# x chunks held to the fifth weight slot, GpSimd's roots ahead of weight requests, keys and output tail in another order, gate waits by halves

## The chip, the cores and the metric

One Trainium2 chip; the kernel runs on 8 cores, four to a die. The metric is the device time of the slowest core in microseconds. Engines: PE (TensorE, matmul), ACT (ScalarE), DVE (VectorE), POOL (GpSimd), SP (SyncE); the weights are requested by POOL's queue, x, rows and states by SP's and ACT's.

## The reference, cut to what matters

```python
def _layer(x, mod, rope, S0f, S0b, g_norm, ...):
    hh = _rms(x, g_norm[0]) * (1 + mo(1)) + mo(0)
    x = x + 0.5 * mo(2) * _rms(_swiglu(hh, w_ffn1_in, w_ffn1_out), g_norm[1])
    hh = _rms(x, g_norm[2]) * (1 + mo(4)) + mo(3)
    y, Sf, Sb = _mixer(hh, rope, S0f, S0b, w_in, ...)
    x = x + mo(5) * _rms(y, g_norm[3])
    hh = _rms(x, g_norm[4]) * (1 + mo(7)) + mo(6)
    x = x + 0.5 * mo(8) * _rms(_swiglu(hh, w_ffn2_in, w_ffn2_out), g_norm[5])
```

`mod` is `silu(c) @ w_ada + b_ada`, 9 rows of 1024. The mixer projects `hh` to q, k, v, g, u, vs and two gates; q and k (4 heads of 128) are turned by rope for the sample sequences; a forward and a backward retention run over chunks of 128 tokens with a state of 128x256 per head; their sum is normalised, gated by silu(g) and multiplied by a weight, beside it a spatial gate `u * sp(vs)`; both, gated, go through `w_out`. Outputs: the tokens of both groups and the prompts' two final states. D_MODEL is 1024, D_FF 2816.

## The kernel before

Each core has 1536 tokens in 12 chunks of 128: chunks 0 to 7 are group G=0, chunks 8 to 11 group G=1. The stages are `ada0`/`ada` (the rows of `mod`), FFN1 (`hid`, `y`), the mixer and FFN2 (`hid` with L=2, `y`). `T(L,c)` turns the normalised chunk c into `hT` (PE transposes it, L598, ACT copies it, L813); before it `sq(L,c)` takes the sum of squares on ACT (L804), POOL makes the root from it (`rstd`: L1245, then L1248) and `pre(L,c)` scales and shifts on DVE (L1013, L1019). `post(L,c)` is the same behind a layer: square L827, root on POOL, L1038 and L1041 on DVE. A `hid(L,j,t)` is 16 matmuls, ACT's silu (L834) and a multiply on DVE (L1052).

The mixer's keys are made backwards: `K(G,c)` is 24 matmuls (keys and values of chunk c), ACT's copy of v (L840), DVE's work on k (rope L1059 to L1070 in G=0, a cast L1081 in G=1, then L1084); `UB(c)` is four matmuls that add chunk c to the backward state, DVE's state step (L1093) and ACT's cast of the state (L856). A state is written out by `S_out(n)`. While K(0,8..0) runs, chunks 8 to 11 of the mixer are still being normalised; while K(1,11..8) runs, so are FFN2's chunks 5 to 7 behind `W`, the product with `w_out`. The first `q` of G=1 starts behind the last backward state.

The five engines run five programs (`pe_prog`, `act_prog`, `dve_prog`, `pool_prog`, `sp_prog`), each generated by walking one hand-written list of steps, `order(on)` from L146; a step emits what its engine has of it. So within an engine everything runs in the list's order, and a wait holds all that stands behind it. `Marks` turns named events into semaphore waits. `Ring(8)` hands out the 8 PSUM banks in turn, each with what it must wait for (`take`, `take2`), or a bank by number (`give`). Weights come in 186 pieces of 512 KB through 12 slots: POOL's `weights()` is called at each step and requests every piece whose slot is freed by a step that PE's list has reached. `setup` of `sp_prog` loads x chunk 0 at the start, chunks 1 to 3 once the fourth weight slot has landed (L1313), chunks 4 to 7 once the fifth has.

In the mixer's loop of G=1, `g` is one of the products over tokens: `toks2` puts its two halves of 512 columns into two banks given by number, 2 and 3, and both halves wait for what both banks wait for: bank 2 for a silu on ACT, bank 3 for a `hid` multiply on DVE.

Of the kernel before, what the change touches and what calls it, by code (L numbers as in the profile page):

```python
# [146 lines left out]
def order(on):  # L147
# [77 lines left out]
    for G in range(2):
# [58 lines left out]
        if G == 0:  # L284
            for c in range(8):
                on("W", 0, c)
                if c >= 2:
# [45 lines left out]
def build_program():  # L333
# [21 lines left out]
    with es:  # L355
# [1216 lines left out]
```

## Time and profile before

| | us |
|---|---|
| median of 3 runs | 1289.35 (1289.06 to 1289.48) |
| the profiled execution | 1288.03 |
| its span, slowest core (5) | 1286.5 |
| spans of the 8 cores | 1282.2 to 1286.5 |
| PE busy on core 5 | 1209.8 (94%) |
| DVE, ACT, POOL busy | 564.0, 378.3, 223.9 |

The span runs from a core's first to its last instruction; the profiled execution's own time is 1.5 us above it. PE is busy for 94% of the span at a mean granted clock of 0.977, so what can change is the 6% in which PE waits and the stretches in which its clock is below full. The page's chain of waits puts 86% of the span on PE, 4% each on DMA and DVE.

### The profile page before, as it was taken

What the parts mean: (1) busy time and instruction counts of PE and PEld (TensorE: products, weight loads), DVE (VectorE), ACT (ScalarE), POOL (GpSimd) and SP (SyncE); (2) the same over time, 40 slices, a digit from 0 to 9 for tenths busy, and PEclk for the clock granted to TensorE, in tenths of its full rate; (3) what the DMA queues carried; (4) which work ended last, traced back from release to release, by engine and by line L of the source; (5) the groups of instructions that cost most, each with busy time, mean ns of one, the idle gap of its engine ahead of it and who ended that gap; (6) DMA issues with size and microseconds to landing.
All of it is one profiled execution on the core that took longest, in us unless ns stands there. A gap on an engine that the chain in (4) does not pass through costs nothing.

```text
span 1286.5 us, 17684 instructions; the slowest of 8 cores (1282.2 to 1286.5 us)
## 1 busy us (share of the span) xinstructions
PE 1209.8 (94%) x6321; PEld 577.9 (45%) x6321; DVE 564.0 (44%) x865; ACT 378.3 (29%) x557; POOL 223.9 (17%) x395
## 2 busy tenths in 40 slices
PE   5399999999999889999999978998999999999997
PEld 2244444444444444554444434454444444444443
DVE  3534122221453787987533485467435221121232
ACT  3333111111221534883211254362123211111111
POOL 2300111110112222332000241222112010000000
PEclk9599999999999998999999998999999999999999
DMA  9991799989236955049444559679976473331332
GB/s 156 219 201 27 115 169 172 169 142 194 85 117 155 209 114 125 17 78 194 73 83 66 123 157 197 130 126 158 176 131 149 89 124 51 56 56 52 116 115 98
DMA packets 44987, 160.17 MB, mean 125 GB/s; under 512 B 5779, under 2 KB 5979, under 8 KB 44894
## 3 DMA queue, kind: packets, MB, share of 16 engines
q0 software_dynamic: 27312, 97.66, 46.5%
q1 hardware_dynamic: 15862, 55.10, 14.3%
q10 hardware_dynamic: 1728, 6.29, 1.3%
q8 instruction: 52, 0.85, 0.3%
q14 instruction: 33, 0.27, 0.1%
HBM read 231.44 MB, written 25.24 MB: 200 GB/s over the span
## 4 chain that ended last, share of the span: by engine, by line
PE 86%; DMA 4%; DVE 4%; issue 2%; ACT 2%; POOL 1%; ACTq 0%; DVEq 0%; SPq 0%; POOLq 0%
PE ps L516 84%; DMA sb_U<-x_in 2%; DMA sb_W<-w_all 2%; PE ps L598 1%; DVE sb_Sb L1093 1%; DVE sb_t L1013 0%; PE ps L672 0%; ACT sb_Sfbf L870 0%; POOL sb_rst L1248 0%; PE ps L708 0%; DVE sb_t L1038 0%; POOL sb_rst L1245 0%; DVE sb_xn L1019 0%; POOL sb_W L1237 0%; ACT sb_U L856 0%
## 5 line engine op out<-in xcount | busy, mean ns | idle before, releaser
L516 PE MATMUL ps<-sb_hT,sb_W 128*128 128x512 bf16 x2688 | 596.6, 381 | 6.2 <-ACT sb_hT L813 6.2
L516 PEld LDWEIGHTS ps<-sb_hT,sb_W 128*128 128x128 bf16 x2688 | 261.8, 98 | 317.5 <-issue 13.6
L516 PE MATMUL ps<-sb_W,sb_U 128*128 128x512 bf16 (+1 forms) x1312 | 284.9, 378 | 15.9 <-DMA sb_W<-w_all 14.8
L1052 DVE TENSOR_TENSOR sb_U<-sb_tmp,ps 128x512 bf16<-128x512 f32 x132 | 90.6, 687 | 321.4 <-PE ps L516 302.7
L1237 POOL DMA_DIRECT2D sb_W<-w_all x186 | 100.6, 550 | 594.0 <-PE ps L516 571.0
L516 PEld LDWEIGHTS ps<-sb_W,sb_U 128*128 128x128 bf16 x1312 | 129.5, 99 | 165.1 <-issue 18.0
L516 PE MATMUL ps<-sb_W,sb_hT 128*128 128x512 bf16 x768 | 177.1, 386 | 13.9 <-DVE sb_Sb L1093 5.1
L834 ACT ACTIVATE sb_tmp<-ps 128x512 f32<-128x512 f32 x132 | 78.8, 597 | 330.3 <-PE ps L516 322.4
L516 PEld LDWEIGHTS ps<-sb_W,sb_hT 128*128 128x128 bf16 x768 | 74.5, 99 | 101.8 <-issue 21.3
L1038 DVE SCALAR_TENSOR_TENSOR sb_t<-ps,sb_rst,sb_RG 128x1024 f32<-128x1024 f32 x35 | 44.9, 1284 | 146.9 <-POOL sb_rst L1248 139.0
L827 ACT ACTIVATE sb_junk<-ps 128x1024 bf16<-128x1024 f32 x35 | 35.8, 1023 | 197.1 <-PE ps L516 197.1
L516 PE MATMUL ps<-sb_U,sb_W 128*128 128x512 bf16 x384 | 86.8, 379 | 0.6 <-DVE sb_W L1180 0.6
L1245 POOL TENSOR_SCALAR sb_rst<-sb_ssq 128x1 f32<-128x1 f32 x72 | 21.0, 292 | 345.4 <-ACT sb_junk L827 208.9
L913 ACT ACTIVATE sb_tmp<-ps 128x512 f32<-128x512 f32 x48 | 28.6, 597 | 126.3 <-PE ps L516 126.0
L516 PEld LDWEIGHTS ps<-sb_U,sb_W 128*128 128x128 bf16 x384 | 37.5, 98 | 46.2 <-issue 1.1
L1248 POOL TENSOR_TENSOR sb_rst<-sb_rst,sb_cols 128x1 f32<-128x1 f32 x72 | 50.9, 708 | 10.7 <-POOL sb_rst L1245 0.2
L813 ACT ACTIVATE sb_hT<-ps 128x1024 bf16<-128x1024 bf16 x36 | 36.7, 1018 | 41.8 <-PE ps L598 41.8
L1204 DVE TENSOR_TENSOR sb_tmp<-sb_tmp,ps 128x512 f32<-128x512 f32 x24 | 16.5, 687 | 67.3 <-PE ps L516 67.3
L1041 DVE TENSOR_TENSOR sb_xb<-sb_xb,sb_t 128x1024 f32<-128x1024 f32 x35 | 42.9, 1226 | 6.4 <-DVE sb_t L1038 6.4
L516 PE MATMUL ps<-sb_U 128*128 128x256 bf16 (+1 forms) x240 | 37.2, 264 | 3.6 <-DVE sb_Sa L1093 1.4
L598 PE MATMUL ps<-sb_identB,sb_xn 128*128 128x128 bf16 x288 | 23.6, 229 | 14.6 <-DVE sb_xn L1019 14.5
L1019 DVE TENSOR_TENSOR sb_xn<-sb_t,sb_RB 128x1024 bf16<-128x1024 f32 x28 | 34.3, 1226 | 4.3 <-DVE sb_t L1013 2.7
(141 smaller groups left out, 754.8 us busy)
## 6 DMA issues: line engine op xcount, KB each, us to landing
sb_W<-w_all POOLq DMA_DIRECT2D x186, 512.0 KB, 11.7
xs<-sb_xb SPq DMA_DIRECT2D x24, 512.0 KB, 2.9
sb_xb<-xs SPq DMA_DIRECT2D x24, 512.0 KB, 4.1
sb_U<-x_in SPq DMA_DIRECT2D x12, 512.0 KB, 23.8
sb_xb<-x_in SPq DMA_DIRECT2D x12, 512.0 KB, 5.3
y_out<-sb_xb SPq DMA_DIRECT2D x11, 512.0 KB, 2.9
sb_RG<-rows_s SPq DMA_DIRECT2D x7, 512.0 KB, 9.7
st_out<-sb_Sb ACTq DMA_DIRECT2D x6, 512.0 KB, 9.6
```

Of the source, the lines that this page charges most:

```text
L516: ins = pe.matmul(out, lhsT=lhsT, rhs=rhs, start=start, stop=stop)
L598: ins = pe.transpose(out=out[:, k * 128:(k + 1) * 128], in_=src[:, k * 128:(k + 1) * 128], identity=identB[:])
L813: a.activation(out=hT[:, :, cidx * 128:(cidx + 1) * 128], in_=src.rearrange("p (k q) -> p k q", q=128), func=AF.Copy).then_inc(*m.up("act_ ...
L827: a.activation(out=two(junk[:]), in_=pair(b), func=AF.Square, scale=1.0 / 32, accum_out=ssq[:, n:n + 1]).then_inc(*m.up("act_tile", ("post ...
L834: a.activation(out=tmp3[:, i, :], in_=ps[:, banks.at(("a_ps", L, j, t)), :], func=AF.Silu).then_inc(*m.up("act_tile", ("silu", L, j, t)))
L913: a.activation(out=tmp3[:, i, :], in_=ps[:, banks.at((f"g{nm}_ps", e, t)), :], func=AF.Sigmoid).then_inc(*m.up("act_tile", (f"sig_{nm}", e ...
L1019: v.tensor_tensor(out=xn[:, n % 2, :], in0=t1[:], in1=RB_(L, cidx)[:], op=ALU.add).then_inc(*m.up("dve_tile", ("xn", L, cidx)))
L1038: v.scalar_tensor_tensor(out=two(t1[:]), in0=pair(b), scalar=rst[:, n:n + 1], in1=two(RG[:]), op0=ALU.mult, op1=ALU.mult).then_inc(*m.up(" ...
L1041: v.tensor_tensor(out=x, in0=x, in1=t1[:], op=ALU.add).then_inc(*m.up("dve_tile", ("x", L, cidx)))
L1052: v.tensor_tensor(out=hidden[:, j, t * 512:(t + 1) * 512], in0=tmp3[:, i, :], in1=ps[:, banks.at(("b_ps", L, j, t)), :], op=ALU.mult).then ...
L1237: g.dma_start(out=Wt[i % NSLOT][:], in_=w_all[WIDX[key]]).then_inc(*m.up(f"w{i % NSLOT}", ("w", name), step=16))
L1248: g.tensor_tensor(out=col, in0=col, in1=half[:, 0:1], op=ALU.pow).then_inc(*m.up("pool_tile", done))
```

## The change

- SP's `setup`: chunks 1 to 7 of x all behind the fifth weight slot; the wait for the fourth is gone.
- Start: T(0,0) to T(0,3) stand without the squares of later chunks between them; `sq`/`pre` of chunk 4 come behind T(0,3), those of 5 to 7 behind the first three `hid`. DVE's and SP's part of `ada` is a step of its own, `row`, and rows 0 and 1 stand behind T(0,3).
- POOL's `weights()`: a piece is requested three steps later in the list than it was.
- Keys of G=0: `sq`/`pre` of chunks 9, 10, 11 one K/UB pair later. States 2 and 3 go into `xb[:, 1]` (before: `SS[1]`), with a semaphore of their own (`st_s3`), which changes what state 2, `vs` and one x load wait for.
- Output tail: hid(2,0,0) ahead of T(2,5), hid(2,1,0) ahead of T(2,7); before, both stood behind T(2,7), on either side of K(1,8) and UB(9).
- `toks2` with a given bank: each half waits for its own bank alone.

```diff
     for c in range(4):
-        on("pre", 0, c + 1)
+        if c < 3:
+            on("pre", 0, c + 1)
         on("T", 0, c)
         if c < 2:
             on("ada", c)
-        on("sq", 0, c + 4)
+    on("row", 0)
+    on("row", 1)
+    on("sq", 0, 4)
+    on("pre", 0, 4)
...
     on("K", 0, 7)
     on("post", 0, 11)
-    on("sq", 1, 9)
-    on("pre", 1, 9)
     on("T", 1, 8)
     on("K", 0, 6)
     on("UB", 7)
+    on("sq", 1, 9)
+    on("pre", 1, 9)
+    on("K", 0, 5)
+    on("UB", 6)
+    on("T", 1, 9)
     on("sq", 1, 10)
     on("pre", 1, 10)
-    on("T", 1, 9)
-    on("K", 0, 5)
-    on("UB", 6)
+    on("K", 0, 4)
+    on("UB", 5)
+    on("T", 1, 10)
...
             on("pre", 2, 6)
+            on("hid", 2, 0, 0)
             on("T", 2, 5)
             on("sq", 2, 7)
             on("pre", 2, 7)
...
             on("UB", 10)
+            on("hid", 2, 1, 0)
             on("T", 2, 7)
-            on("hid", 2, 0, 0)
             on("K", 1, 8)
             on("UB", 9)
-            on("hid", 2, 1, 0)
             on("UB", 8)
...
-            return xb[:, 0, :] if n < 2 else SS[(n // 2) % 2][:]
+            return xb[:, n // 2, :] if n < 4 else SS[(n // 2) % 2][:]
...
             def toks2(group, wname, cidx, last, *frees, at=None):
-                b, before = banks.take2(group, *frees) if at is None else banks.give(at, 2, group, *frees)
+                if at is None:
+                    b, before = banks.take2(group, *frees)
+                    free = [before, before]
+                else:
+                    free = [banks.give(at + 1, 1, group, *frees)[1]]
+                    b, before = banks.give(at, 1, group, *frees)
+                    free.insert(0, before)
                 for half in range(2):
-                    toks(group, b + half, before, wname + (half,), cidx, last, half == 1)
+                    toks(group, b + half, free[half], wname + (half,), cidx, last, half == 1)
...
-                        if slots.freed[names[i - NSLOT]] > at["stage"]:
+                        if slots.freed[names[i - NSLOT]] > at["stage"] - 3:
...
-                for w in m.need("sp", ("w", ("ada", 1, 3))):
-                    s.wait_ge(*w)
-                for i in range(1, 4):
-                    load_xst(i)
                 for w in m.need("sp", ("w", ("ada", 0, 0))):
                     s.wait_ge(*w)
-                for i in range(4, 8):
+                for i in range(1, 8):
                     load_xst(i)
```

ACT at the start, from the square of chunk 3 on (`sb_junk` is the square's, `sb_hT` the copy's, `sb_tmp3` silu's output; `ld_xst` is the landing of an x chunk). Before:

```order
L804 ACTIVATE sb_junk,sb_ssq<-sb_U 128x1024 [waits ld_xst3,act_tile]
L813 ACTIVATE sb_hT<-ps 128x8x128 [waits pe_sum]
L804 ACTIVATE sb_junk,sb_ssq<-sb_U 128x1024 [waits ld_xst4,act_tile]
L813 ACTIVATE sb_hT<-ps 128x8x128 [waits pe_sum]
L804 ACTIVATE sb_junk,sb_ssq<-sb_U 128x1024 [waits ld_xst5,act_tile]
L813 ACTIVATE sb_hT<-ps 128x8x128 [waits pe_sum]
L804 ACTIVATE sb_junk,sb_ssq<-sb_U 128x1024 [waits ld_xst6,act_tile]
L813 ACTIVATE sb_hT<-ps 128x8x128 [waits pe_sum]
```

After, where the lines stand 15 further down:

```order
L819 ACTIVATE sb_junk,sb_ssq<-sb_U 128x1024 [waits ld_xst3,act_tile]
L828 ACTIVATE sb_hT<-ps 128x8x128 [waits pe_sum] x4
L819 ACTIVATE sb_junk,sb_ssq<-sb_U 128x1024 [waits ld_xst4,act_tile]
L819 ACTIVATE sb_junk,sb_ssq<-sb_U 128x1024 [waits ld_xst5,act_tile]
L849 ACTIVATE sb_tmp3<-ps 128x512 [waits pe_sum]
L828 ACTIVATE sb_hT<-ps 128x8x128 [waits pe_sum]
L819 ACTIVATE sb_junk,sb_ssq<-sb_U 128x1024 [waits ld_xst6,act_tile]
L849 ACTIVATE sb_tmp3<-ps 128x512 [waits pe_sum]
```

The copy of chunk 3, the last that the first `hid` needs, stood behind the squares of chunks 4 to 6 and stands ahead of all of them now.

POOL at the end of `W` and in the keys of G=1 (`sb_W` requests with their slots, L1245/L1248 the roots, L1276 a multiply for the forward keys of chunk 8). Before:

```order
L1237 DMA sb_W0<-w_all 128x2048 [waits pe_sum]
L1245 TENSOR_SCALAR sb_rst<-sb_ssq 128x1 [waits act_tile]
L1248 TENSOR_TENSOR sb_rst<-sb_rst,sb_cols 128x1 [waits pool_tile]
L1245 TENSOR_SCALAR sb_rst<-sb_ssq 128x1 [waits act_tile]
L1248 TENSOR_TENSOR sb_rst<-sb_rst,sb_cols 128x1 [waits pool_tile]
L1245 TENSOR_SCALAR sb_rst<-sb_ssq 128x1 [waits act_tile]
L1248 TENSOR_TENSOR sb_rst<-sb_rst,sb_cols 128x1 [waits pool_tile]
L1245 TENSOR_SCALAR sb_rst<-sb_ssq 128x1 [waits act_tile]
L1248 TENSOR_TENSOR sb_rst<-sb_rst,sb_cols 128x1 [waits pool_tile]
L1237 DMA sb_W1<-w_all 128x2048 [waits pe_sum]
...
L1237 DMA sb_W6<-w_all 128x2048 [waits pe_sum]
L1276 TENSOR_TENSOR sb_U<-sb_U,sb_kd 128x512 [waits dve_tile,pe_sum]
```

After (L1252 the requests, L1260/L1263 the roots, L1291 the multiply):

```order
L1260 TENSOR_SCALAR sb_rst<-sb_ssq 128x1 [waits act_tile]
L1263 TENSOR_TENSOR sb_rst<-sb_rst,sb_cols 128x1 [waits pool_tile]
L1260 TENSOR_SCALAR sb_rst<-sb_ssq 128x1 [waits act_tile]
L1263 TENSOR_TENSOR sb_rst<-sb_rst,sb_cols 128x1 [waits pool_tile]
L1252 DMA sb_W9<-w_all 128x2048 [waits pe_sum]
...
L1252 DMA sb_W0<-w_all 128x2048 [waits pe_sum]
L1260 TENSOR_SCALAR sb_rst<-sb_ssq 128x1 [waits act_tile]
L1263 TENSOR_TENSOR sb_rst<-sb_rst,sb_cols 128x1 [waits pool_tile]
L1260 TENSOR_SCALAR sb_rst<-sb_ssq 128x1 [waits act_tile]
L1263 TENSOR_TENSOR sb_rst<-sb_rst,sb_cols 128x1 [waits pool_tile]
L1291 TENSOR_TENSOR sb_U<-sb_U,sb_kd 128x512 [waits dve_tile,pe_sum]
L1252 DMA sb_W1<-w_all 128x2048
```

The fence of before begins with the last of four requests (slots 9 to 0), and four roots stand behind them, those of chunk 5, of `post` 7, and of chunks 6 and 7. Now the first two stand ahead of the four requests and two behind. The requests for slots 1 to 6 have moved behind the multiply of chunk 8, whose wait for PE now holds them.

PE in the same place (L598 the transposes of chunks 5, 6, 7; `sb_U` four matmuls UB11, UB10, UB9, UB8; `sb_W1,sb_hT` the first of a `K`; `sb_hT,sb_W7`/`W8` the two `hid`; `sb_W9` the first `q`). One row of each piece stands; before, from the transpose of chunk 5:

```order
L598 MATMUL ps<-sb_identB,sb_xn 128x128 [waits dve_tile]
...
L516 MATMUL ps<-sb_U 128x256 [waits act_tile]
...
L516 MATMUL ps<-sb_W1,sb_hT 128x512 [waits act_tile]
...
L598 MATMUL ps<-sb_identB,sb_xn 128x128 [waits act_tile,dve_tile]
...
L516 MATMUL ps<-sb_U 128x256 [waits dve_tile]
...
L598 MATMUL ps<-sb_identB,sb_xn 128x128 [waits dve_tile]
...
L516 MATMUL ps<-sb_hT,sb_W7 128x512 [waits w7]
...
L516 MATMUL ps<-sb_W1,sb_hT 128x512 x4
...
L516 MATMUL ps<-sb_U 128x256 [waits dve_tile]
...
L516 MATMUL ps<-sb_hT,sb_W8 128x512 [waits act_tile,w8]
...
L516 MATMUL ps<-sb_U 128x256 [waits dve_tile,act_tile]
...
L516 MATMUL ps<-sb_W9,sb_hT 128x512 [waits dve_tile,w9]
```

After, from the first `hid` (L613 the transposes):

```order
L525 MATMUL ps<-sb_hT,sb_W7 128x512 [waits w7,act_tile]
...
L613 MATMUL ps<-sb_identB,sb_xn 128x128 [waits dve_tile]
...
L525 MATMUL ps<-sb_U 128x256 [waits act_tile]
...
L525 MATMUL ps<-sb_W1,sb_hT 128x512 [waits dve_tile]
...
L613 MATMUL ps<-sb_identB,sb_xn 128x128 [waits dve_tile]
...
L525 MATMUL ps<-sb_U 128x256 [waits dve_tile]
...
L525 MATMUL ps<-sb_hT,sb_W8 128x512 [waits dve_tile,w8]
...
L613 MATMUL ps<-sb_identB,sb_xn 128x128 [waits act_tile]
...
L525 MATMUL ps<-sb_W1,sb_hT 128x512 x4
...
L525 MATMUL ps<-sb_U 128x256 [waits dve_tile]
...
L525 MATMUL ps<-sb_U 128x256 [waits act_tile,dve_tile]
...
L525 MATMUL ps<-sb_W9,sb_hT 128x512 [waits dve_tile,w9]
```

The two `hid` stand ahead of the transposes of chunks 5 and 7, and nothing stands between the last K and the two state products behind it.

## Rows read from the trace of the kernel before

**Rows 1.** The page's busy times (share of the span), core 5.
```profile
PE 1209.8 (94%) x6321; PEld 577.9 (45%) x6321; DVE 564.0 (44%) x865; ACT 378.3 (29%) x557; POOL 223.9 (17%) x395
```


**Rows 2.** Span and granted TensorE clock of two cores.
```profile
core 2: 1285.9 us, clock 0.974
...
core 5: 1286.5 us, clock 0.977
```


**Rows 3.** Timeline, PE, core 5: start, duration, work [idle before <-releaser].
```profile
60.19 1.01 PE L598 MATMUL ps<-sb_identB,sb_xn 128*128 128x128 bf16 x8 [2.79 <-DVE sb_xn L1019]
64.88 1.44 PE L516 MATMUL ps<-sb_hT,sb_W 128*128 128x512 bf16 x3 [3.68 <-ACT sb_hT L813]
```


**Rows 4.** Timeline, PE, core 2, the same place.
```profile
63.02 2.34 PE L516 MATMUL ps<-sb_hT,sb_W 128*128 128x512 bf16 x5 [1.65 <-ACT sb_hT L813]
```


**Rows 5.** Timeline, ACT, core 5, 38 to 66 us.
```profile
47.99 1.06 ACT L804 ACTIVATE sb_junk<-sb_U 128x1024 bf16<-128x1024 f32 x1 [3.13 <-DMA sb_U<-x_in]
...
62.67 1.06 ACT L804 ACTIVATE sb_junk<-sb_U 128x1024 bf16<-128x1024 f32 x1 [2.71 <-DMA sb_U<-x_in]
...
63.73 1.00 ACT L813 ACTIVATE sb_hT<-ps 128x1024 bf16<-128x1024 bf16 x1
```


**Rows 6.** Timeline, SP, core 5, 0 to 66 us.
```profile
23.38 8.44 SPq L1297 DMA_DIRECT2D sb_U<-x_in  x7
```


**Rows 7.** Timeline, DVE, core 5, 40 to 66 us.
```profile
57.09 0.42 DVE L1006 SCALAR_TENSOR_TENSOR sb_Sb<-sb_Sb,sb_xb 128x256 f32<-128x256 f32 x1
57.43 1.28 DVE L1013 SCALAR_TENSOR_TENSOR sb_t<-sb_U,sb_rst,sb_RA 128x1024 f32<-128x1024 f32 x1
```


**Rows 8.** Timeline, PE, core 5, keys and backward states of G=0.
```profile
448.27 0.61 PE L598 MATMUL ps<-sb_identB,sb_xn 128*128 128x128 bf16 x8 [0.92 <-DVE sb_xn L1019]
```


**Rows 9.** Timeline, PE, core 5, end of Wo and keys of G=1.
```profile
771.78 1.01 PE L598 MATMUL ps<-sb_identB,sb_xn 128*128 128x128 bf16 x8 [4.49 <-DVE sb_xn L1019]
...
773.44 6.88 PE L516 MATMUL ps<-sb_W,sb_hT 128*128 128x512 bf16 x24
...
782.19 0.60 PE L516 MATMUL ps<-sb_U 128*128 128x256 bf16 x4 [1.43 <-DVE sb_Sa L1093]
...
786.69 5.34 PE L516 MATMUL ps<-sb_W,sb_hT 128*128 128x512 bf16 x24
...
792.31 3.62 PE L516 MATMUL ps<-sb_hT,sb_W 128*128 128x512 bf16 x16
...
799.27 1.02 PE L516 MATMUL ps<-sb_W,sb_hT 128*128 128x512 bf16 x4 [2.91 <-DVE sb_Sb L1093]
```


**Rows 10.** Timeline, ACT, core 5, the same stretch.
```profile
768.00 1.01 ACT L813 ACTIVATE sb_hT<-ps 128x1024 bf16<-128x1024 bf16 x1
```


**Rows 11.** Timeline, DVE, core 5, the same stretch.
```profile
780.40 1.65 DVE L1093 SCALAR_TENSOR_TENSOR sb_Sa<-sb_Sb,sb_cc,ps 128x256 f32<-128x256 f32 x4
```


**Rows 12.** Timeline, POOL, core 5, the same stretch.
```profile
764.80 0.61 POOL L1237 DMA_DIRECT2D sb_W<-w_all  x1 [5.41 <-PE ps L516]
...
767.99 0.22 POOL L1245 TENSOR_SCALAR sb_rst<-sb_ssq 128x1 f32<-128x1 f32 x1
...
769.37 1.35 POOL L1248 TENSOR_TENSOR sb_rst<-sb_rst,sb_cols 128x1 f32<-128x1 f32 x1
...
788.26 0.61 POOL L1237 DMA_DIRECT2D sb_W<-w_all  x1 [10.64 <-PE ps L516]
...
796.51 1.03 POOL L1276 TENSOR_TENSOR sb_U<-sb_U,sb_kd 128x512 bf16<-128x512 bf16 x1 [3.41 <-PE ps L516]
```


**Rows 13.** DMA view, core 5, 788 to 793 us: issues, KB each, median us to landing.
```profile
sb_W<-w_all POOLq DMA_DIRECT2D x6, 512.0 KB, 22.5
```


**Rows 14.** Windows, core 5: length, busy (instructions) by engine, PEclk, DMA share.
```profile
766.00:784.00 18.00, 12.08 (x72) 6.52 (x71) 14.52 (x18) 9.47 (x13) 6.68 (x11) 0.81 0.90 175
```


**Rows 15.** Timeline, PE, core 5, mixer loop of G=1.
```profile
817.09 5.34 PE L516 MATMUL ps<-sb_W,sb_hT 128*128 128x512 bf16 x24 [1.05 <-DVE sb_U L1052]
...
852.35 3.61 PE L516 MATMUL ps<-sb_W,sb_hT 128*128 128x512 bf16 x16 [0.65 <-DVE sb_U L1052]
```

More of the change, by code:

```diff
@@ L173, in order @@
             on("ada", 2)
+            on("row", 2)
     for j in range(8):
@@ L180, in order @@
             on("ada", j // 2 - 1)
+            on("row", j // 2 - 1)
     for c in range(9):
@@ L209, in order @@
     on("UB", 7)
+    on("sq", 1, 9)
[3 more added lines that the diff above has]
+    on("T", 1, 9)
     on("sq", 1, 10)
     on("pre", 1, 10)
-    on("T", 1, 9)
-    on("K", 0, 5)
-    on("UB", 6)
+    on("K", 0, 4)
+    on("UB", 5)
+    on("T", 1, 10)
     on("sq", 1, 11)
     on("pre", 1, 11)
-    on("T", 1, 10)
-    on("K", 0, 4)
-    on("UB", 5)
+    on("K", 0, 3)
+    on("UB", 4)
     on("T", 1, 11)
-    for c in range(3, -1, -1):
+    for c in range(2, -1, -1):
         on("K", 0, c)
@@ L499, in S_free @@
         def S_free(n):
-            return [("st_s", n - 3)] if n % 2 == 0 and n > 4 else [("xn", 1, 11)] if n in (2, 4) else []
+            return [("st_s", n - 3)] if n % 2 == 0 and n > 6 else [("xn", 1, 11)] if n in (4, 6) else [("st_x", 9), ("xn", 1, 9)] if n == 2 else []
         m = Marks()
@@ L847, in store @@
                     a.wait_ge(*w)
-                a.dma_start(out=st_out[cidx // 4, (cidx % 4) // 2, d], in_=S_out(n)).then_inc(*m.up(f"st_s{(n // 2) % 2 if n > 1 else 2}", ("st_s", n), step=16))
+                a.dma_start(out=st_out[cidx // 4, (cidx % 4) // 2, d], in_=S_out(n)).then_inc(*m.up(f"st_s{(n // 2) % 2 if n > 3 else 2 + n // 2}", ("st_s", n), step=16))
             def UB(cidx):
@@ L896, in vs @@
                     store(n_f(last))
-                free = [("vn", cidx - 2)] if cidx - 2 >= first else [("rg", last - 1 + cidx % 2)] if G else [("st_x", 9), ("xn", 1, 9)] if cidx else [("st_s", 1), ("Sb", 5), ("Sbbf", 5)]
+                free = [("vn", cidx - 2)] if cidx - 2 >= first else [("rg", last - 1 + cidx % 2)] if G else [("st_s", 2 * cidx + 1), ("Sb", 5 - 2 * cidx), ("Sbbf", 5 - 2 * cidx)]
                 for w in m.need("act", ("vs_ps", cidx), *free):
@@ L990, in ada0, with row @@
                 t1_by[0] = ("RA", 0, 0)
-            def ada(r):
+            def row(r):
                 i = r // 3
@@ L1212, in gates @@
                     gain(G, e + 2)
-            steps = {"setup": setup, "ada0": ada0, "ada": ada, "pre": pre, "post": post, "hid": hid, "K": K, "UB": UB, "q": q, "qa": qa, "qd": qd, "uf": uf, "sc": sc, "o": o, "rg": rg_, "vst": vst, "vn": vn, "sp": sp, "gates": gates}
+            steps = {"setup": setup, "ada0": ada0, "row": row, "pre": pre, "post": post, "hid": hid, "K": K, "UB": UB, "q": q, "qa": qa, "qd": qd, "uf": uf, "sc": sc, "o": o, "rg": rg_, "vst": vst, "vn": vn, "sp": sp, "gates": gates}
             order(lambda name, *a: steps[name](*a) if name in steps else None)
@@ L1329, in load_x @@
                 src = x_in if L == 0 else xs
-                held = [("rg", 7)] if n == 15 else [("rg", 11)] if n == 23 else [("Sf", 0), ("Sfbf", 0)] if n == 14 else [("st_s", 1), ("Sb", 5), ("Sbbf", 5)] if n == 12 else []
+                held = [("rg", 7)] if n == 15 else [("rg", 11)] if n == 23 else [("Sf", 0), ("Sfbf", 0)] if n == 14 else []
                 for w in m.need("sp", *([("st_x", n - 12)] if L else [("adar", 8)]), *held, *([("st_x", n - 4), ("xn",) + divmod(n + 8, 12)] if n >= 4 else [])):
@@ L1333, in load_x, with rows @@
                 s.dma_start(out=xb[:, n % 4, :], in_=src[cidx * 128:(cidx + 1) * 128, :]).then_inc(*m.up(f"ld_x{n % 4}", ("ld_x", L, cidx), step=16))
-            def ada(r):
+            def rows(r):
                 for w in m.need("sp", ("adar", r)):
@@ L1407, in end @@
                     s.wait_ge(*w)
-            steps = {"setup": setup, "ada": ada, "pre": pre, "post": post, "K": K, "vn": vn, "y": y, "end": end}
+            steps = {"setup": setup, "row": rows, "pre": pre, "post": post, "K": K, "vn": vn, "y": y, "end": end}
             order(lambda name, *a: steps[name](*a) if name in steps else None)
```

1 line of the change is left out of this document (added).

## Prediction

> **What bounds the kernel now.** The page's busy times first: PE works 1209.8 us, 94% of the span [rows 1], so a change counts only where PE waits or where its clock is low. The view of all cores next: core 5 is slowest at 1286.5, core 2 stands 0.6 below it [rows 2], so a gain on core 5 alone would be worth 0.6. Then PE's timeline, stretch by stretch, each start with the idle time ahead of it and its releaser. The change touches four places, and in each the reader should see who ends the wait. At the start the first `hid` waits 3.68 us for ACT's copy of chunk 3 [rows 3]. In the keys of G=0 two transposes, T9 and T10, wait 0.92 us each for DVE (the first stands in [rows 8]). At the end of Wo, T(2,5) waits 4.49 us for DVE, UB10 1.43 and the first `q` of G=1 2.91, both for a state [rows 9]. In the loop of G=1 four products wait for the `hid` multiply, from 1.05 in the first to 0.65 in the last [rows 15].
>
> **The start.** On core 5 T3 ran at 60.19 and its 8 transposes take 1.01 [rows 3], so a copy could have begun at 61.3. It began at 63.73, because the square of chunk 6 stood ahead of it on ACT and waited until 62.67 for x [rows 5]. With T3's copy ahead of all those squares the 2.4 us are gone. Against that, x chunks 1 to 3 are asked for one weight slot later. They were asked for from 23.38 on [rows 6], and the square of chunk 3 began at 47.99 [rows 5], 24.6 later. My estimate is that the fifth slot, without x beside it, lands near 28; chunk 3 then comes at 52.6. From there: square 1.06 with 0.2 of read-out, the root 0.8, two DVE operations of 1.28 [rows 7] with their gaps 2.7, transposes 1.0, copy 1.1, together 6.9: the first `hid` at 59.5 instead of 64.88. DVE is no later itself, since its three row operations of 0.42 [rows 7] no longer stand between the chunks. That is −5.4 on core 5. On core 2 the copy waited less, and the first `hid` began at 63.02 [rows 4]; 59.2 for it is −3.8. Core 2 then leads: 1285.9 − 3.8 = 1282.1 against 1286.5 is **−4.4** for the kernel. If each of the three chunks takes a microsecond more, −1; if they came as early as now, −7.5. Later `hid` are not starved by coming sooner: in all of that stage no wait of PE is one for weights.
>
> **Keys of G=0.** A pair of K and UB costs PE about 5.2 + 0.5 from start to start (24 matmuls 5.34 and 4 of 0.60 as in [rows 9]) and the transposes 0.5, 6.2 in all; with the wait of 0.92 a pair comes every 7.1, which is DVE's pace with rope, key multiply, state and one normalisation. Two pairs wait so now. One pair later, T8 stays as it is, and T9, T10, T11 each stand behind a pair that holds a normalisation: three waits of about 0.9 in place of two: **+0.8**. Bounds: −1.8 (both waits gone, as DVE gets ahead in the first pair), +1.8 (a fourth as well). Moving states 2 and 3 frees a wait for a store that had long landed: 0.
>
> **Roots ahead of requests.** In FFN1, FFN2 and the loops POOL has nothing late beside its requests: 0. At the end of Wo it counts. Four requests began at 764.80 and held the root of chunk 5 until 767.99 [rows 12]. It would now run at 765.8, and T(2,5)'s input is ready 1.8 us sooner, near 769.8. The root of chunk 6 still comes behind the four requests, at about 772.5, and with it the rest of DVE's work.
>
> A root's second operation took 1.35 us at 769.37 [rows 12], while DVE was normalising; I count 0.8 for both operations of a root. The Trainium skill, "SBUF — State Buffer", section "Who interferes with whom", says that a DVE instruction with two inputs in SBUF contends with a GpSimd instruction that reads SBUF. The trace agrees with its 1.35. By that rule the root of chunk 5, which now falls beside DVE's key multiply, ends about 0.6 later than in my sum, which would be −4.3 in place of −4.9.
>
> **The Wo tail.** hid(2,0,0) needs T4's copy, which ended at 769.0 [rows 10], so PE works from 769.1 instead of 771.78 [rows 9]. It takes 3.5; T5, UB11 and K9 follow until 778.8. On DVE: chunk 5 to 769.8, `post` 7 to 772.4, chunk 6 from 773.3 to 775.9, the new `hid` multiply 0.7; chunk 7, whose square now stands behind silu and T5's copy and whose root runs beside DVE, from 777.4 to 780.0; then state 11, 1.65 [rows 11]: UB10 at 781.8. PE has got ahead only to stand 2.6 us for this. Then UB10, hid(2,1,0), T7, K8, at full clock until 791.6, against 786.69 + 5.34 = 792.03 [rows 9]: −0.4. The clock: behind the 4.49 us wait the 24 matmuls of K9 took 6.88 against 5.34 [rows 9], and the granted clock of that stretch is 0.81 [rows 14], a mixture of the levels 1.2 and 2.4 GHz. I take the same price behind the new hole, with its transposes: +2.0. Behind K8 comes a chain of ACT and DVE: copy of v, two casts, two states. From K8's end to the first `q` at 799.27 it is 7.2 us, of which hid(2,1,0) filled 3.5 at 792.31 [rows 9]. Now nothing fills it. That costs nothing by itself, as the chain is as long as before, but the idle time of about 6.3 leaves the `q` on the lower clock for longer: +0.6. Together **+2.2**. Bounds: −1.5 (the clock holds, and the chain is shorter by the multiply of 0.7 that stood in it), +6 (K9 runs slowly too, and each hole is paid twice).
>
> **Gate by halves.** The four waits are 3.50 us together, the first and last in [rows 15], each released by DVE's multiply. The first half needs only bank 2, whose silu comes ahead of the multiply, and its 8 matmuls (a third of 5.34, 1.8) cover what is left of the wait: **−3.5**. Bounds: −3.5, since no more is there, and 0, if bank 2 were late as well; I take the first, as silu has to be over before the multiply can begin.
>
> Sum: −4.4 + 0.8 + 2.2 − 3.5 = −4.9. The profiled execution took 1288.03, 1.3 below the median; it becomes 1283.1, and the median of 1289.35 becomes **1284.4**.
>
> **Rivals.** *More gain*: both tails come out as the lists read. DVE is ahead in the keys of G=0 (−1.8), and in the Wo tail the clock stays up and the chain is shorter (−1.5): −4.4 − 1.8 − 1.5 − 3.5 = −11.2, 1278; with one of them, near 1281. For it speaks that hid(2,0,0) is as long as the hole it goes into; against it that UB10's wait is DVE's and that DVE gets no less work. *Less*: x chunk 3 comes two microseconds later than I think, or the Wo tail costs 5, or the halves give little: each near 1287. *Slower*: the requests for slots 1 to 6 went out from 788.26 on and took 22.5 us at the median [rows 13]. They now stand behind the multiply that ran at 796.51 [rows 12] and would begin near 797.5, 9.3 later. The first `g` reads slots 1 to 3 at 817.09 to 818.4 [rows 15]; slot 3, asked for at 790, would be asked for at 799.3 and at 22.5 us lands at 821.8. If the queue behind is longer still, 825: PE waits 7 us, and with the lower clock behind such a wait some 9.5 are lost: −4.9 + 9.5, 1294. It decides once slot 3 lands more than 8 us later than now. Against it: the DMA queue is what makes the 22.5 us, and who asks later finds it shorter.
>
> **How the numbers follow.** A measurement of this kernel can tell about 0.2%, 2.6 us, from no change. The forecast has 0.50, more gain 0.20, less 0.22, slower 0.08. The range, 1279.5 to 1288.5, holds the forecast with its bounds and most of more and of less. Faster by over 2.6 us: 0.50 + 0.20 + 0.04 of less = 0.74; within it the other 0.18 of less; slower 0.08.
>
> **What the profile after would show.** The first `hid` near 59.5 on core 5 and 59.2 on core 2, and no square between the four copies ahead of it; three waits near 0.9 in the keys of G=0; UB10 released by DVE's state with slow matmuls behind it, and some 6 us without work ahead of the first `q`; no wait for the `hid` multiply in the loop of G=1. The forecast is wrong if the first `hid` still starts after 62, if the transposes of chunks 9 to 11 do not wait, if the first `q` of G=1 comes earlier than the start's gain explains, or if a `g` waits for a weight.

## The result, and the profile after

The changed kernel takes 1293.77 us against 1289.48 for the kernel before, medians of 11 executions each. Medians are over all executions, a few of which run several per cent slower on one die whatever the kernel, and ratios compare the others alone. The ratio is 1.0032 (95% interval 1.0022 to 1.0042), so the changed kernel is about 4.1 us slower where 4.9 faster was forecast. Its profiled execution has a span of 1293.4 us on core 4. First the page's busy times [rows 1] and the view of all cores [rows 2]:

```profile
PE 1211.1 (94%) x6206; PEld 580.2 (45%) x6321; DVE 564.1 (44%) x865; ACT 378.3 (29%) x557; POOL 224.1 (17%) x395
```

```profile
core 2: 1279.8 us, clock 0.977
core 3: 1289.5 us, clock 0.975
core 4: 1293.4 us, clock 0.968
core 5: 1283.0 us, clock 0.975
```

The same view of before has core 4 at

```profile
core 4: 1284.7 us, clock 0.976
```

The busy times of [rows 1] and of this page are of two different cores, 5 and 4, so their small difference says nothing. Core by core, core 4's span grew by 8.7 us and its PE was busy for 1211.1 us instead of 1204.2, so 6.9 of the 8.7 are matmuls that ran longer, at a granted clock of 0.968 instead of 0.976, and only 1.8 are waiting, net of the waits that the change removed. On core 1 the busy time makes 5.1 of the 7.0 us by which its span grew (1210.4 to 1215.5). So the new waits cost more than their idle time, by the slow matmuls behind them. And the cores have come apart. Before, their spans lay within 4.3 us; now core 2 is at 1279.8 and core 4 at 1293.4, and in each neighbouring pair (0 and 1, 2 and 3, 4 and 5, 6 and 7) one core is ahead of the other by 2 to 10 us.

To see where, the span was cut at points that PE's timeline shows on every core: first `hid`, T(1,0), T(1,8), first product with the forward state of G=0, first `sp` of G=0, T(2,0), T(2,4), and the same two of G=1. What lies between two such points is the same work in both kernels, in another order where the change moved it. Lowest and highest of the 8 cores, in us:

| stretch | before | after | after, no hold (e1) |
|---|---|---|---|
| first `hid` at | 59.9 to 64.9 | 56.2 to 61.9 | 55.3 to 60.4 |
| T(1,0) to T(1,8) | 84.7 | 84.7 to 89.8 | 84.7 |
| T(1,8) to forward state, G=0 | 63.6 to 66.7 | 64.0 to 66.9 | 64.2 to 67.0 |
| forward state to `sp`, G=0 | 91.2 | 92.1 to 93.8 | 91.2 to 91.3 |
| T(2,0) to T(2,4) | 23.6 | 24.4 to 27.5 | 23.7 |
| T(2,4) to forward state, G=1 | 54.0 to 55.7 | 55.9 to 57.4 | 56.0 to 57.5 |
| forward state to `sp`, G=1 | 54.6 | 51.9 | 51.7 to 51.9 |

The start and the last row gain, as forecast. Three stretches that were forecast at nothing lose up to 5, 2.6 and 1 to 4 us on a core. The row T(2,4) to forward state holds the Wo tail's loss and also the first of the four gate waits, which is gone. The start, PE of core 5 and of core 3, the earliest but one and the last of the eight [rows 3]:

```profile
54.21 1.01 PE L613 MATMUL ps<-sb_identB,sb_xn 128*128 128x128 bf16 x8 [2.18 <-DVE sb_xn L1034]
56.49 4.00 PE L525 MATMUL ps<-sb_hT,sb_W 128*128 128x512 bf16 x9 [1.26 <-ACT sb_hT L828]
```

```profile
60.01 0.61 PE L613 MATMUL ps<-sb_identB,sb_xn 128*128 128x128 bf16 x8 [2.11 <-DVE sb_xn L1034]
61.88 4.42 PE L525 MATMUL ps<-sb_hT,sb_W 128*128 128x512 bf16 x10 [1.26 <-ACT sb_hT L828]
```

The first `hid` now waits 1.26 us for the copy of T3 and nothing stands between. It comes 8.4 us earlier on core 5 and 2.0 later on core 3, which began it at 59.9 before.

The first stretch that loses, PE of core 4 from K(0,8) on [rows 8]; first the row of before that holds the same K(0,8) whole, then the rows of after:

```profile
423.01 5.34 PE L516 MATMUL ps<-sb_W,sb_hT 128*128 128x512 bf16 x23
```

```profile
421.77 4.48 PE L525 MATMUL ps<-sb_W,sb_hT 128*128 128x512 bf16 x19
429.64 1.58 PE L525 MATMUL ps<-sb_W,sb_hT 128*128 128x512 bf16 x4 [3.38 <-DMA sb_W<-w_all]
...
435.98 3.61 PE L525 MATMUL ps<-sb_W,sb_hT 128*128 128x512 bf16 x16 [1.47 <-DVE sb_t L1053]
...
446.75 0.61 PE L613 MATMUL ps<-sb_identB,sb_xn 128*128 128x128 bf16 x8 [1.10 <-DVE sb_xn L1034]
```

The second row of after is the find: in K(0,8) PE waits 3.38 us for a weight, a wait that no core had before. With the four matmuls behind it, 1.58 instead of some 0.87, that is the 4.1 us that core 4 loses in this stretch. The next line waits for DVE, as it did before, and the last shows the first of the three waits of T9 to T11 that were forecast (1.10, 0.92 and 0.92). The requests on POOL of this core, before and then after:

```profile
396.48 0.61 POOL L1237 DMA_DIRECT2D sb_W<-w_all  x1 [0.78 <-PE ps L516]
...
404.25 0.53 POOL L1237 DMA_DIRECT2D sb_W<-w_all  x1 [2.06 <-PE ps L598]
406.47 0.22 POOL L1245 TENSOR_SCALAR sb_rst<-sb_ssq 128x1 f32<-128x1 f32 x1 [1.70 <-ACT sb_junk L804]
...
407.37 0.61 POOL L1237 DMA_DIRECT2D sb_W<-w_all  x1
```

```profile
405.23 0.23 POOL L1260 TENSOR_SCALAR sb_rst<-sb_ssq 128x1 f32<-128x1 f32 x1 [10.76 <-ACT sb_junk L819]
...
406.12 2.21 POOL L1252 DMA_DIRECT2D sb_W<-w_all  x4
416.04 0.22 POOL L1260 TENSOR_SCALAR sb_rst<-sb_ssq 128x1 f32<-128x1 f32 x1 [7.71 <-ACT sb_junk L819]
...
416.94 2.22 POOL L1252 DMA_DIRECT2D sb_W<-w_all  x4
```

Before, each request went out as its slot came free, from 396.48 on, while POOL had nothing else to do. Now four go out together at 406.12, since they stand behind a root that waits for ACT, and the next four at 416.94, behind another. Before, the last four matmuls of K(0,8) on core 4 began at about 427.3 (20 of 24 at 0.216 us each behind 423.01); their weight, asked for at 407.37, landed by the DMA view 13.0 us later, at 420.4, with 7 us to spare. After, it is asked for 9.6 us later, and the lead of core 4 over its old self was 1.2 us: the 7 to spare are gone and 3.4 of waiting are left.

The second stretch, core 5, PE and then POOL, each before and after:

```profile
566.70 0.60 PE L516 MATMUL ps<-sb_U 128*128 128x256 bf16 x4 [1.22 <-ACT sb_xb L900]
...
567.58 3.62 PE L516 MATMUL ps<-sb_W,sb_hT 128*128 128x512 bf16 x16
```

```profile
561.32 0.60 PE L525 MATMUL ps<-sb_U 128*128 128x256 bf16 x4 [2.12 <-ACT sb_xb L915]
...
562.20 5.30 PE L525 MATMUL ps<-sb_W,sb_hT 128*128 128x512 bf16 x16
```

```profile
553.63 1.49 POOL L1237 DMA_DIRECT2D sb_W<-w_all  x2 [1.31 <-PE ps L516]
557.03 1.15 POOL L1282 TENSOR_TENSOR sb_U<-sb_U,sb_qdec 128x512 bf16<-128x512 bf16 x1 [1.92 <-ACT sb_U L861]
558.42 1.03 POOL L1260 TENSOR_TENSOR sb_rn<-sb_rn,sb_cols 128x4 f32<-128x4 f32 x1 [0.24 <-DVE sb_rn L1141]
```

```profile
550.75 1.16 POOL L1297 TENSOR_TENSOR sb_U<-sb_U,sb_qdec 128x512 bf16<-128x512 bf16 x1 [4.59 <-ACT sb_U L876]
551.84 1.18 POOL L1252 DMA_DIRECT2D sb_W<-w_all  x2
553.02 1.05 POOL L1275 TENSOR_TENSOR sb_rn<-sb_rn,sb_cols 128x4 f32<-128x4 f32 x1
```

Two requests of 0.6 us each used to go out at 553.63, while POOL waited for ACT. Held, they stand behind the query multiply and directly ahead of the head norm (L1275), which starts 1.1 us behind the multiply's end instead of 0.24. PE's wait grows from 1.22 to 2.12, and behind that longer wait the 16 matmuls take 5.30 instead of 3.62, at a granted clock of 0.68 in that window (562.2 to 567.5) where it was 1.00 before: 0.9 and 1.7, together the 2.6 of the table.

The third stretch, DVE of core 1:

```profile
746.62 1.22 DVE L1056 TENSOR_TENSOR sb_xb<-sb_xb,sb_t 128x1024 f32<-128x1024 f32 x1 [3.66 <-DMA sb_xb<-xs]
```

`post` waits 3.66 us for an x chunk. Two weights that were asked for near 720 and 723 us now go out at 732.3 and 732.9, and move beside the x chunks, which take up to 10.8 us to land on this core instead of 4.6 at most.

The Wo tail, PE of core 4 [rows 9], and the gate of G=1 [rows 15]:

```profile
787.05 1.01 PE L525 MATMUL ps<-sb_U 128*128 128x256 bf16 x4 [3.64 <-DVE sb_Sa L1108]
788.28 5.13 PE L525 MATMUL ps<-sb_hT,sb_W 128*128 128x512 bf16 x15 [0.22 <-ACT sb_U L871]
...
806.65 1.91 PE L525 MATMUL ps<-sb_W,sb_hT 128*128 128x512 bf16 x4 [5.75 <-DVE sb_Sb L1108]
```

```profile
823.90 0.39 PE L525 MATMUL ps<-sb_U 128*128 128x128 bf16 x4
824.13 5.34 PE L525 MATMUL ps<-sb_W,sb_hT 128*128 128x512 bf16 x24
```

UB10 waits 3.64 us for its state, the `hid` behind it is slow (15 matmuls in 5.13), and 5.75 us stand ahead of the first `q`: the picture that was forecast, with a longer wait for UB10 than the 2.6 us of the prediction. The 24 matmuls at 824.13 start as soon as the four ahead of them are through; no wait for the `hid` multiply is left, and no `g` waits for a weight.

The root of chunk 5, POOL of core 4, and behind it the one of `post` 7:

```profile
771.48 0.56 POOL L1263 TENSOR_TENSOR sb_rst<-sb_rst,sb_cols 128x1 f32<-128x1 f32 x1
...
774.04 1.51 POOL L1263 TENSOR_TENSOR sb_rst<-sb_rst,sb_cols 128x1 f32<-128x1 f32 x1
```

The first was over at 772.04, when DVE's key multiply had just begun (at 771.92), and took 0.56 on every core; the second ran beside DVE's normalising and took 1.51.

### The profile page after: what moved, and what is told of

It reads as the page before. It is cut to its first block, busy times and chain, and to the rows that moved or that the text cites. A ratio compares the mean times of both kernels' runs of the same rounds, so it can differ in the third digit from the quotient of the medians.

```text
span 1293.4 us, 17551 instructions; the slowest of 8 cores (1279.8 to 1293.4 us)
## 1 busy us (share of the span) xinstructions
PE 1211.1 (94%) x6206; PEld 580.2 (45%) x6321; DVE 564.1 (44%) x865; ACT 378.3 (29%) x557; POOL 224.1 (17%) x395
## 4 chain that ended last, share of the span: by engine, by line
PE 84%; DMA 5%; DVE 3%; issue 3%; ACT 2%; POOL 2%; ACTq 0%; SPq 0%; DVEq 0%; POOLq 0%
PE ps L525 82%; DMA sb_W<-w_all 3%; DMA sb_U<-x_in 1%; PE ps L613 1%; DMA sb_xb<-xs 1%; DVE sb_t L1028 1%; ACT sb_U L871 1%; POOL sb_rst L1263 0%; PE ps L687 0%; POOL sb_rst L1260 0%; DVE sb_xn L1034 0%; POOL sb_W L1252 0%; PE ps L723 0%; DVE sb_Sb L1108 0%; DVE sb_t L1053 0%
## 5 line engine op out<-in xcount | busy, mean ns | idle before, releaser
L1252 POOL DMA_DIRECT2D sb_W<-w_all x186 | 100.8, 553 | 487.5 <-PE ps L525 473.2
L1260 POOL TENSOR_SCALAR sb_rst<-sb_ssq 128x1 f32<-128x1 f32 x72 | 22.5, 312 | 412.7 <-ACT sb_junk L842 252.9
L1263 POOL TENSOR_TENSOR sb_rst<-sb_rst,sb_cols 128x1 f32<-128x1 f32 x72 | 49.3, 684 | 10.8 <-POOL sb_rst L1260 0.4
L613 PE MATMUL ps<-sb_identB,sb_xn 128*128 128x128 bf16 x288 | 23.5, 228 | 10.7 <-DVE sb_xn L1034 10.3
## 6 DMA issues: line engine op xcount, KB each, us to landing
sb_U<-x_in SPq DMA_DIRECT2D x12, 512.0 KB, 23.6
```

Source lines behind the costliest of these rows:

```text
L613: ins = pe.transpose(out=out[:, k * 128:(k + 1) * 128], in_=src[:, k * 128:(k + 1) * 128], identity=identB[:])
L1252: g.dma_start(out=Wt[i % NSLOT][:], in_=w_all[WIDX[key]]).then_inc(*m.up(f"w{i % NSLOT}", ("w", name), step=16))
L1263: g.tensor_tensor(out=col, in0=col, in1=half[:, 0:1], op=ALU.pow).then_inc(*m.up("pool_tile", done))
```

## Experiments

"Before" was measured anew beside each batch, at 1289.0 to 1290.4; ratios are to it, and a gain or loss in us is the ratio's. Two theories at first. H: the hold of the requests costs what was forecast at 0. S: the earlier start moves the cores against each other in the DMA queues.

**e1_no_hold.** The change without its hold:

```diff
-                        if slots.freed[names[i - NSLOT]] > at["stage"] - 3:
+                        if slots.freed[names[i - NSLOT]] > at["stage"]:
```

> The changed kernel with one number put back: POOL requests a weight as soon as its slot is freed, not three steps later. Theory H (the hold is the cause: the weights of K(0,8) are asked for late, and two requests stand ahead of a root in the loop of G=0): the wait of 3.4 to 4.1 us for a weight near 429 us goes on every core, the 2.1 us wait with slow matmuls behind it near 561 us becomes 1.2, and the time falls by 7 to 10 us, to about 1285. Theory S (the earlier start or the new order of keys shifts the cores against each other in the DMA queues): the weight wait stays on four cores and the time stays within 2 us of the changed kernel's 1293.8.

1287.07, ratio 0.9978 (0.9969 to 0.9987). Against the changed kernel's 1.0032 that is −0.0054, 7.0 us. The table's last column shows all three stretches as before.

**e2_hold_only.** The kernel before with `- 3` in that line.

> The kernel before with the hold of three steps alone. Theory H: slower than before by 5 to 9 us (1295 to 1298), with a wait of PE for a weight in K(0,8) on one core of each pair and 2.6 us lost at the second to last chunk of the loop of G=0. Theory S: within 1.5 us of the kernel before, no wait for a weight.

1298.07, ratio 1.0074 (1.0061 to 1.0086): +9.5 us, with the start untouched. T(1,0) to T(1,8) is 84.7 to 89.8, the loop of G=0 92.1 to 93.8, T(2,0) to T(2,4) 24.5 to 28.3. Theory S falls. The 9.5 is a little above the 5 to 9 expected.

**e3_start_only, e8_order_only, e9_xwait_only.** The start alone, whole and in two parts:

```diff
# e8: the order, with row split off; e9: the wait; e3: both
-        on("sq", 0, c + 4)
+    on("row", 0)
+    on("row", 1)
+    on("sq", 0, 4)
+    on("pre", 0, 4)
...
-                for w in m.need("sp", ("w", ("ada", 1, 3))):
-                    s.wait_ge(*w)
-                for i in range(1, 4):
-                    load_xst(i)
```

> The kernel before with the new start alone: x chunks behind the fifth weight, no squares between the copies, rows behind T3. Theory H: the first hid 3 to 8 us earlier per core and nothing given back: faster by 3 to 5 us (1284.5 to 1286.5). Theory S: the weight wait in K(0,8) appears here too and the time is 1290 or more.

> The new order of the start alone, with x chunks 1 to 3 still asked for behind the fourth weight. If the squares of chunks 4 to 6 ahead of the copies were the cost: the first hid comes as early as with the whole new start, -2 us. If it is the x wait that lets the weights by: no more than -0.7.

> The kernel before with x chunks 1 to 3 asked for behind the fifth weight slot, in the old order of the start. If the wait for x works only together with the new order (squares of later chunks stand ahead of the copies, and they come later now): 0 to +2. If it gains by itself: -0.5 to -1.

e3: 1286.91, 0.9978 (0.9968 to 0.9987). e8: 1287.81, 0.9981 (0.9972 to 0.9990). e9: 1291.23, 1.0015 (1.0007 to 1.0024). The order is worth 2.5 us: the latest first `hid` of the eight cores comes at 63.8 in e8 and at 62.4 in e3, where it was 64.9. The later x alone costs 1.9, the upper end of its expectation; on top of the order it makes a difference of 0.4, which the intervals don't tell from nothing.

**e4_halves_only.** The diff of `toks2` alone.

> The kernel before with the bank wait of each half alone. Both theories: the four waits for the hid multiply in the loop of G=1 (3.5 us) are gone: -3.5 us, 1286. If the first half had to wait for its silu as well: no change.

1287.12, 0.9976 (0.9966 to 0.9987): −3.1 us. The last stretch of the table is 51.7 to 51.9 instead of 54.6. The first of the four waits lies ahead of it, and there T(2,4) to forward state takes 52.8 on five cores where 54.0 was the least before.

**e6_keys_only, e7_wo_only.** The keys of G=0 with their states, and the two `hid`, each alone, with the diffs shown ahead.

> The new order of the keys of G=0 with states 2 and 3 in the x buffer alone. By the prediction +0.8 (three waits of 0.9 in place of two). Theory K (the third wait and the one of T9 at 1.1 put the stage behind the next one's clock too): the stage from T8 to the first product with the forward state takes 66.9 us on nearly every core, 64.3 to 66.6 before: +1 to +2. Theory N: no difference.

> hid(2,0,0) and hid(2,1,0) ahead of T(2,5) and T(2,7) alone, in the kernel before. Without the hold the root of chunk 5 stays behind four requests. By the prediction's sum +2.2: UB10 waits 3 to 4 us for its state, and 5 to 6 us stand ahead of the first q: 1290.5 to 1292. Rival: the hid fill the 4.5 us hole and the tail gains 1.5.

e6: 1290.38, 1.0001 (0.9991 to 1.0010): nothing. The stretch is 64.1 to 66.9 over the cores, as before, so theory N holds. e7: 1293.42, 1.0021 (1.0012 to 1.0031): +2.7, near the +2.2 that was forecast. Its stretch T(2,4) to forward state is 56.5 to 58.7.

**e5_start_halves.** The two parts that gain, together.

> The kernel before with the new start and the waits by halves, the two parts that gained alone. If they add: -2.1 and -1.9 of the medians, or by stages 3 us at the start of the slowest core and 2.9 us in the loop of G=1: 1283.5 to 1285. If the other parts of the change are worth something without the hold, this is no faster than the changed kernel without it (1287.1).

1282.99, 0.9944 (0.9932 to 0.9956): −7.2 (5.7 to 8.8), which agrees with the parts' 5.9. The changed kernel without its hold (e1) gains 4.4 less than this, so there the Wo tail, with the keys' 0.1, cost more than the 2.7 of e7, though the intervals don't tell the two apart.

**e10_best_four_held, e11_best_first_hid, e12_best_both.** On top of e5:

```diff
# e10, e12
-                        if slots.freed[names[i - NSLOT]] > at["stage"]:
+                        if slots.freed[names[i - NSLOT]] > at["stage"] - (3 if 117 <= i <= 120 else 0):
# e11, e12
             on("pre", 2, 6)
+            on("hid", 2, 0, 0)
             on("T", 2, 5)
...
             on("T", 2, 7)
-            on("hid", 2, 0, 0)
             on("K", 1, 8)
```

> New start and halves (1283.0), and the hold only for the four requests at the end of Wo, so that the roots of chunk 5 and post 7 stand ahead of them. T(2,5) should start 1.8 us earlier and the stage from T4 to the first product with the forward state of G=1 take 51 instead of 52.8 us, if DVE behind it follows; no change if the root of chunk 6, still behind the four, sets the end.

> New start and halves, and of the Wo tail's change hid(2,0,0) ahead of T(2,5) alone; hid(2,1,0) stays behind UB9, where it covers the chain to the first q. If the uncovered chain is what makes the changed Wo tail cost 2 to 3 us, this one costs nothing or gains up to 1.5 (T4 to the forward state 51.5 to 53 us). If the wait of UB10 for its state and the clock behind it are the cost, it is 1.5 us slower than with start and halves alone.

> Both of the two before together. The earlier root of chunk 5 and the filled hole: if PE is held by DVE's chain up to UB10, no faster than the better of the two; if they add, 1280 to 1281.

e10: 1285.31, 0.9968 (0.9956 to 0.9981), 3.1 us above e5 by the ratios, whose intervals just touch, and 2.3 by the medians. e11: 1280.88, 0.9934 (0.9920 to 0.9947). e12: 1280.98, 0.9932 (0.9919 to 0.9946). PE of core 0 in e10:

```profile
765.36 0.94 PE L611 MATMUL ps<-sb_identB,sb_xn 128*128 128x128 bf16 x8 [2.59 <-DVE sb_xn L1032]
...
777.12 1.01 PE L523 MATMUL ps<-sb_U 128*128 128x256 bf16 x4 [3.42 <-DVE sb_Sa L1106]
...
778.78 5.48 PE L523 MATMUL ps<-sb_hT,sb_W 128*128 128x512 bf16 x16
```

T(2,5) waits 2.59 instead of 4.50, as forecast for the early root, but UB10 waits 3.42 instead of 1.31 on that core: the wait moves to the state. The four matmuls behind it take 1.01 instead of 0.60 and the `hid` 5.48 instead of 3.62, and on three cores, this one among them, the stretch is 56.2 instead of 52.8; on the others it is 52.2 to 53.5. PE of core 7 in e11:

```profile
763.49 3.62 PE L523 MATMUL ps<-sb_hT,sb_W 128*128 128x512 bf16 x16
768.14 0.61 PE L611 MATMUL ps<-sb_identB,sb_xn 128*128 128x128 bf16 x8 [1.04 <-DVE sb_xn L1032]
...
778.55 0.60 PE L523 MATMUL ps<-sb_U 128*128 128x256 bf16 x4 [3.24 <-DVE sb_Sa L1106]
...
786.90 3.62 PE L523 MATMUL ps<-sb_hT,sb_W 128*128 128x512 bf16 x16
...
793.86 3.39 PE L523 MATMUL ps<-sb_W,sb_hT 128*128 128x512 bf16 x8 [2.91 <-DVE sb_Sb L1106]
```

With hid(2,1,0) back at 786.90, between UB9 and UB8, the wait ahead of the `q` is 2.91 again, and UB10's is 3.24. Against e5, e11 is 2.1 us lower by the medians and 1.3 by the ratios, whose intervals overlap; its stretch is 49.3 to 53.7 where e5 has 52.8 on all cores. The full Wo tail loses 2.7 over before. So the uncovered chain is what the tail costs, and filling the hole costs nothing and may gain a little. e12, with the early root on top of e11, is no different from it (50.1 to 53.2 in that stretch): the early root costs only where no `hid` stands ahead of T(2,5).

**e13_hold_key_weights, e14_hold_two_loop, e15_hold_two_x, e16_hold_others.** The hold for single requests, in the kernel before; `i` counts the 186 pieces:

```diff
-                        if slots.freed[names[i - NSLOT]] > at["stage"]:
+                        if slots.freed[names[i - NSLOT]] > at["stage"] - (3 if 70 <= i <= 74 else 0):
# e14: i in (87, 88)   e15: i in (115, 116)
# e16: i not in (70, 71, 72, 73, 74, 87, 88, 115, 116)
```

> The kernel before with the hold for five weight requests alone, those of the keys' first four products and one more (pieces 70 to 74, asked for from 396 to 414 us). If this place is the greater part of the hold's 9 us: the wait of 3 to 4 us for a weight near 430 us, with DVE's wait behind it, on one core of each pair, the stage from T(1,0) to T(1,8) 89 instead of 84.7 us there, +4 to +5.5. If the parts elsewhere (the late normalisation in the loop of G=0, the end of Wo) are the greater: +1.

> The kernel before with the hold for pieces 87 and 88 alone, which then stand behind the query multiply of chunk 6 and directly ahead of its head norm in the loop of G=0. If a request ahead of the norm is what costs there: 0.9 us on the wait near 566 us and 1.7 us of slow matmuls behind it on most cores, +1.5 to +2.6, nothing elsewhere. If the 93.8 us of that stage come from something else in the hold: 0.

> The kernel before with the hold for pieces 115 and 116 alone, asked for at 720 and 723 us and then 10 us later, beside the reloads of x at the start of Wo. If their flow is what makes an x chunk land late: the stage from T(2,0) to T(2,4) 24.5 to 28 us instead of 23.6 on one core of each pair, +1 to +3. Otherwise 0.

> The kernel before with the hold for every request but nine: 70 to 74, 87, 88, 115, 116. If these nine carry the whole cost of the hold: within 1.5 us of the kernel before, or up to 1.5 faster through the root of chunk 5 at the end of Wo. If the hold has a further cost, +2 or more.

e13: 1293.41, 1.0030 (1.0019 to 1.0040), +3.9. e14: 1292.89, 1.0033 (1.0022 to 1.0043), +4.2. e15: 1294.14, 1.0039 (1.0026 to 1.0051), +5.0. e16: 1291.92, 1.0021 (1.0011 to 1.0031), +2.7. The rows on which they rest: PE of core 3 in e13; PE of core 5 in e14; DVE of core 0 in e15.

```profile
434.89 1.86 PE L516 MATMUL ps<-sb_W,sb_hT 128*128 128x512 bf16 x4 [3.86 <-DMA sb_W<-w_all]
```

```profile
568.61 0.60 PE L516 MATMUL ps<-sb_U 128*128 128x256 bf16 x4 [2.12 <-ACT sb_xb L900]
...
569.49 5.30 PE L516 MATMUL ps<-sb_W,sb_hT 128*128 128x512 bf16 x16
```

```profile
743.62 1.23 DVE L1041 TENSOR_TENSOR sb_xb<-sb_xb,sb_t 128x1024 f32<-128x1024 f32 x1 [4.81 <-DMA sb_xb<-xs]
```

Each held group makes by itself the wait that it makes in the changed kernel: 3.86 us for a weight; 2.12 and a slow 5.30 behind it; 4.81 us for x. In e16 only T(2,4) to the forward state of G=1 differs, 57.5 us on three cores, which is e10's place. e13 came out just under the 4 to 5.5 expected, e14 and e15 above their 1.5 to 2.6 and 1 to 3, and e16 shows that the hold costs something beyond the nine requests. The four parts add to 15.8 where the whole hold costs 9.5. The metric is the slowest of eight cores, and the sum supposes that one core bears every loss in full; in e2's trace none does (core 2 loses 4.3, 2.6 and 4.7 in the three stretches and nothing in the fourth, core 0 loses 5.0, 0.9, 3.5 and 2 to 3.5). That this accounts for the whole gap is argued, not shown. e15's 5.0 is the loss of its most hit core (28.7 against 23.6 for the stretch). e14's 4.2 (2.8 to 5.5) is more than the 2.6 of its stretch; another 0.3 lies in the last stretch of the table (54.9 for 54.6 on all cores), and what the rest is stays open.

## Why the prediction was wrong

- **Cores.** The forecast took core 5's and core 2's starts of one execution as theirs. The start varies within a pair: one core's first `hid` comes early, its neighbour's late, and which of the two changes from one execution to another (cores 4 and 5: 60.2 and 56.5 in the changed kernel, 56.5 and 59.4 in e3). So core 5's gain of 8.4 and core 3's loss of 2.0 between two executions are in part this. By the slowest core the start gives −2.8 (e3), not −4.4; the mechanism, squares out of the copies' way, was right (e8), and the size was taken from single cores.
- **Keys of G=0.** Forecast +0.8, measured +0.1 with an interval of −1.2 to +1.3 (e6). Three waits, the first of 1.10, stand there as said, and what they add is too small to see.
- **Roots ahead of requests.** This is the step that failed, a term put at nothing: "In FFN1, FFN2 and the loops POOL has nothing late beside its requests: 0." It asked whether POOL's other work was late, and that is the wrong question for a request that is moved. A held request stands behind the wait of the step that it now follows. Measured: 7.0 us in the change (e1) and 9.5 alone (e2). Three places make it, none of them at the one place that the rivals watched: weights with 7 us to spare asked for 10 us later (e13), two requests put from an idle stretch to a place ahead of a norm (e14), two transfers moved onto an x reload (e15). The rival called slower had the right mechanism, a held weight that lands late, and the wrong place: no `g` waited. That its 1294 meets the measured 1293.8 is luck, as its 9.5 us were worked out for a wait that never came.
- **The early root.** T(2,5)'s input does come 1.9 us sooner, near the forecast 1.8, but nothing is gained by it. Where no `hid` stands ahead of T(2,5), UB10 waits 2.1 longer and PE is slow behind that (e10, +3.1). In the changed kernel, where one does, it makes no difference: T(2,4) to forward state is 55.9 to 57.4 with the hold and 56.0 to 57.5 without, and e12 equals e11. This may be why the hold costs 9.5 alone and 7.0 in the change; the difference was not taken apart.
- **Wo tail.** Forecast +2.2, measured +2.7 (e7), by the mechanism named: a wait for UB10's state with slow matmuls behind it, and nothing to cover the chain ahead of the `q`. Beside the halves it may cost more (e1 against e5).
- **Halves.** Forecast −3.5, measured −3.1 with an interval of −4.4 to −1.7 (e4). The four waits are gone: 2.9 us in the last stretch of the table, and some 1.2 ahead of it (54.0 to 52.8).

The sum without the hold was −4.9 and is −2.8 (e1), the rest of the way to +4.1 is the hold. The prediction set the root of chunk 5 beside DVE's key multiply; it ran ahead of it, and its second operation took 0.56. So the 0.6 that the prediction drew from the Trainium skill ("SBUF — State Buffer", "Who interferes with whom") did not arise there. The trace agrees with the rule itself at the next root, which took 1.51 beside DVE's normalising.

## What to carry to other kernels

A request that goes out early in an idle stretch is not free to move: for each one that moves, take the landing and the first use from the trace, and see what its engine waits for ahead of its new place. Work that fills one hole must not be taken from another that hides a chain: one `hid` moved cost nothing, both cost 2.7 us. Look at the latest of all cores stage by stage, since what costs one core of a pair nothing can cost its neighbour 4 to 5 us (cores 0 and 1 in e13). Compare a core with itself, and look at its busy time as well as its waits: core 4's grew by 6.9 us with the same matmuls. The version to keep is e11, the new start, the halves and hid(2,0,0) ahead of T(2,5): 1280.9 us, 0.66% under the kernel before.

## What the runs showed of the hardware

- The cores come in pairs in what they get from the DMA: with equal programs and requests, the weight asked for at 416.94 on core 4 landed 12.6 us later, and the one asked for at 413.14 on core 5 7.8 us later. In the changed kernel PE's wait for a weight in K(0,8) was 2.9 to 4.1 us on cores 1, 3, 4 and 6, one of each pair, and 0 to 1.0 us on their neighbours; with the hold alone (e2) the longer waits, 3.4 to 3.6, were on cores 0, 2, 4 and 6. That a pair shares a path to memory is argued from this, not shown.
- A wait of PE grown by 0.9, from 1.22 to 2.12 us, cost 1.7 us on top, by slow matmuls behind it (16 in 5.30 instead of 3.62).
- Two weight requests moved beside the x reloads made an x chunk land up to 10.8 us behind its request instead of 4.6 at most (core 1), and DVE wait for it by 4.81 us in e15.
- Two requests take 1.2 us of POOL, enough to set PE back by 0.9 through the norm behind them.
